# Gathering the experts' rows from a rounded part and its remainder, one pass each, with the norm factor applied on the copy

## The chip, the core and the metric

The kernel runs on one core of a Trainium2 chip. The metric is the device time of one execution in microseconds. The core's engines work side by side, each on its own queue of instructions, and meet through semaphores: TensorE (PE; its weight loads are listed as PEld), VectorE (DVE), ScalarE (ACT), GpSimd (POOL), and SyncE (SP), which issues most of the DMAs.

## The reference

Two transformer-like blocks run one after the other on 256 tokens of width 1024, all in float32. The first has a gated attention and state-space mixer, a cross-attention and a convolutional feed-forward; the second has a recurrent and gated mixer and then the part that matters here, a mixture of 32 experts, followed by a final norm:

```python
h = h + hybrid_mixer(...)
h = h + hierarchical_moe(rms_norm_2(h, norm2_g), ...)   # router picks 2 of 32 experts per token
return rms_norm_2(h, final_g)

def rms_norm_2(x, g):
    return x * rsqrt(mean(x * x) + EPS) * g

# inside hierarchical_moe, for each expert e and its tokens' rows xblk:
hid = silu(xblk @ w_gate[e]) * (xblk @ w_up[e])
y_rows = hid @ w_down[e]         # weighed by the router and added back to the tokens' rows
```

Each expert has three 1024 x 512 matrices (6 MB), so the 32 experts' weights are 201 MB, all of which are read.

## The kernel before, in words

The dense layers run first, with their weights streamed through a ring of 512 KB units. The expert stage takes the experts two at a time, as 16 pairs of up to 64 tokens per expert. What follows names the lines of the kernel before.

**Loads.** A pair's weights are 12 loads of 1 MB: 8 for the gate and up matrices, 4 for the down matrices. 22 such loads (`HELD`) fit in SBUF at once. The first 22 are issued one by one near the end of the dense part (ACT's queue and `first_load` on SP, L495), each with a semaphore of its own. From then on SP issues wide loads of 2 MB (`wide_load`, L498), each into the place of two narrow ones, and before the n-th it waits until PE has used the loads that were there (`expert_used`, loop at L522). The very first wide load waits until PE has used two loads of pair 0. The last 2 MB are two narrow loads again. The final norm's gain, one row of 4 KB spread to all 128 partitions (512 KB), is loaded on SP's queue ahead of the last early load.

**Before the first pair.** PE turns the residual `x` (features on partitions) into token rows in four PSUM banks (`turn`, L2639), two token tiles by two halves of the width. ACT copies the four banks to `xres` (`residual_rows`, L1035): two early, then two small exps of the router, then two late, then one more exp. In the meantime DVE makes each token's norm factor `rstd`, then works through the router: group and expert selection (`pick`), the weights' sum (waits for ACT's last exp, `rt_exp`), each token's rank within its expert (needs a PE product), the gather matrix of pair 0 (`gather_matrix`, L1872), the largest count per expert (L1882) and from it the number of rounds (L1894). ACT, DVE and PE read that number before they enter the expert loop.

**A pair.** `gather` (L2717) multiplies the token rows by a matrix that has one column for each of the pair's 2 x 64 slots. Its entries are `rstd` where the token sits in that slot, and 0 elsewhere. So the product picks rows, turns them back to features on partitions, and applies the norm factor: 8 feature tiles by 2 token tiles, 16 float32 matmuls of 128x128 by 128x128. ACT evicts the lower four feature tiles times the norm's gain (`gathered_lower`, L1062), DVE the upper four (`gathered_upper`). Then come the gates and ups (64-wide halves of the array for the two experts), the silu and product, a turn of the hidden rows, the downs, the weighing by the router, and `scatter`, which adds the rows back into the PSUM banks. PE's order is written by hand (`experts_of_round` under `block.tensor`): gates of pair p, gather of pair p+1, hidden turn of p, scatter of p-1, downs of p. For the last two pairs the order differs: gates of the last pair, downs of the one before it, scatter, then the last downs.

`scatter` and the dense layers already use products in a rounded float32 (`fp32r`): an operand is held as a rounded part and the remainder, and each part takes one pass through the array. The recorded PE shapes print these as f32. A float32 product appears as two records, each with its own weight load; an `fp32r` product as one.

Of the kernel before, what the change touches and what calls it, by code (L numbers as in the profile page):

```python
# [14 lines left out]
P = 128  # L15
# [151 lines left out]
def program(nc, dram, out):  # L167
    with ExitStack() as ctx:
# [9 lines left out]
        before = sb("before", [P, P])  # L178
        mask_le = sb("mask_le", [P, 3, P])
        half_ones = sb("half_ones", [P, 2])  # L180
        head_sel = sb("head_sel", [MH, MH, P])
# [5 lines left out]
        rt = sb("rt", [P, 24])  # L187
        rb = sb("rb", [P, T])
        bbd = sb("bbd", [P, 2, 4, P])
        w_r = sb("router_weights", [P, KT, 36])[:]  # L190
        b_r = sb("router_bias", [P, 36])[:]
        powers = sb("turn_powers", [P, 2, 2, STILES])[:]
        ptmp = sb("turn_products", [P, 6, STILES])[:]
        arena_at = nc.sbuf_base + -nc.sbuf_base % 32
# [98 lines left out]
        xres = view(0, TT, D)  # L293
# [12 lines left out]
        gat = view(3328, TT, 2 * CAP)  # L306
# [10 lines left out]
        final_row = bbd[:].rearrange("p a b c -> p (a b c)")  # L317
# [18 lines left out]
        expert_in = [sem(f"expert_in{i}") for i in range(HELD)]  # L336
# [51 lines left out]
        tok_sums, xres_ready, final_in = sem("token_sums"), sem("residual_rows"), sem("final_gain_in")  # L388
# [78 lines left out]
        def _(sp):  # L467
# [27 lines left out]
            def first_load(s):  # L495
                sp.dma_start(held[s], one_load(s)).then_inc(expert_in[s], 16)

            def wide_load(n):  # L498
                sp.dma_start(wide[n % WIDE_HELD][:], experts[n]).then_inc(expert_in[2 * (n % WIDE_HELD)], 16)

            def last_loads():
                for n in range(LOADS - 2, LOADS):
                    sp.dma_start(held[n % HELD], one_load(n)).then_inc(expert_in[n % HELD], 16)
# [81 lines left out]
        def _(act):  # L585
# [320 lines left out]
            for j in range(FT):  # L906
# [13 lines left out]
                if j in EARLY_LOADS:  # L920
                    s = EARLY_LOADS[j]
                    act.dma_start(held[s], one_load(s)).then_inc(expert_in[s], 16)
# [9 lines left out]
            act.dma_start(held[19], one_load(19)).then_inc(expert_in[19], 16)  # L932
# [92 lines left out]
            for s in (8, 9, 6):  # L1025
                act.dma_start(held[s], one_load(s)).then_inc(expert_in[s], 16)
            weights_high(UNIT_AT["out2", 4] + 1)
            head_squares(1)
            act.dma_start(held[18], one_load(18)).then_inc(expert_in[18], 16)
# [87 lines left out]
            act.wait_ge(scales, 9)  # L1117
# [7 lines left out]
        def _(dve):  # L1125
# [689 lines left out]
            link(rsqrt(TT))  # L1815
# [39 lines left out]

            dve.wait_ge(rt_exp, TT + 1)
# [110 lines left out]
            dve.wait_ge(final_in, 16)  # L1967
            for i in (1, 2):
                dve.wait_ge(tok_sums, 5 + i + 1)
                some = slice((i // 2) * 512, (i // 2) * 512 + 512)  # L1970
                tt_(result[:, i % 2, some], ybank[i % 2][i // 2][:], final_row[:, some], ALU.mult).then_inc(y_gained, 1)
            token_scale(5).then_inc(scales, 1)
            dve.wait_ge(scales, 9)
            for tt, c in ((0, 0), (1, 1)):
                some = slice(c * 512, c * 512 + 512)
                stt(result[:, tt, some], ybank[tt][c][:], rstd[:, tt:tt + 1], final_row[:, some], ALU.mult, ALU.mult
# [4 lines left out]
        def _(pe):  # L1981
# [733 lines left out]
            pe.wait_ge(xres_ready, 4)  # L2715
# [226 lines left out]
```

## Time and profile before

| | |
|---|---|
| median of three runs | 1107.66 us (1104.63 to 1108.14) |
| the profiled execution's own time | 1107.08 us |
| its span, first to last instruction | 1105.4 us |
| PE busy | 1082.7 us (98%) |
| DVE, ACT busy | 617.5 us (56%), 402.2 us (36%) |
| DMA, whole span | 302.62 MB, mean 274 GB/s |
| expert stage, first gather to the end | 658.3 to 1105.4 us |

A profile's times are microseconds from the span's start. A busy PE is a PE with matmul records open, which overlap, since their ends are modelled. The cost of a run of equal matmuls is therefore read from the distance between starts, and not from the mean duration of one.

### The profile page before, as it was taken

To read this page: it belongs to the slowest core of one execution; us is meant where nothing else is said; L and a number is where in the kernel's file an instruction comes from. 1 tells how busy PE (TensorE), PEld (TensorE's weight loads), DVE (VectorE), ACT (ScalarE), POOL (GpSimd) and SP (SyncE) were. 2 spreads that over 40 slices of the span, in tenths; PEclk is the share of its full clock that TensorE was granted. 3 is DMA by queue.
4 is the path that set the end of the run, shared out by engine and by line. 5 is a ranking of instruction groups with operands and counts; after the bars stand their busy time and mean duration, and the time that the engine had idled before them with its cause. 6 is when DMAs were issued, how large, how long until landed. Compare 5 with 4: busy or idle time off the path is not lost.

```text
span 1105.4 us, 17516 instructions
## 1 busy us (share of the span) xinstructions
PE 1082.7 (98%) x7004; PEld 801.5 (73%) x7004; DVE 617.5 (56%) x1249; ACT 402.2 (36%) x652; POOL 6.0 (1%) x21
## 2 busy tenths in 40 slices
PE   9999999999999999999999999999999999999996
PEld 6988778998899999999799994444444444444442
DVE  4999997777568888887978762221111111111112
ACT  6522336466355554546676331111111111111112
POOL 2000000000000000000000000000000000000000
PEclk9999999999999999999999989999999999999998
DMA  8544323544245767776544598999999999999994
GB/s 301 172 161 145 102 89 114 172 172 134 76 153 174 231 231 242 240 255 193 186 138 131 215 405 371 426 429 427 427 426 428 428 427 428 427 427 427 427 427 165
DMA packets 44883, 302.62 MB, mean 274 GB/s; under 512 B 5248, under 2 KB 6400, under 8 KB 30976
## 3 DMA queue, kind: packets, MB, share of 16 engines
q1 hardware_dynamic: 41616, 287.59, 67.0%
q10 hardware_dynamic: 3184, 13.87, 3.5%
q8 instruction: 58, 0.95, 0.3%
q14 instruction: 25, 0.20, 0.1%
HBM read 300.39 MB, written 1.05 MB: 273 GB/s over the span
## 4 chain that ended last, share of the span: by engine, by line
PE 91%; DVE 4%; ACT 2%; issue 1%; DMA 1%; SPq 0%; ACTq 0%; DVEq 0%
PE psum L1989 90%; DMA ring<-in_stream 1%; DVE w_low L1143 1%; ACT w_high L653 1%; DVE arena L1143 1%; PE psum L2773 1%; DVE rt L1146 0%; PE psum L2779 0%; DVE x L1143 0%; DVE h L1146 0%; SPq L469 0%; SPq L472 0%; DVE h_low L1143 0%; DVE h_low L1146 0%; DVE arena L1140 0%
## 5 line engine op out<-in xcount | busy, mean ns | idle before, releaser
L1989 PE MATMUL psum<-experts_held,arena 128*64 128x512 f32 x1536 | 333.6, 593 | 2.2 <-DVE scatter_turned L1139 1.0
L1989 PEld LDWEIGHTS psum<-experts_held,arena 128*64 128x64 f32 x1536 | 111.2, 137 | 212.0 <-issue 211.1
L1143 DVE TENSOR_TENSOR w_low<-ring,w_high 128x1024 fp32r<-128x1024 f32 x150 | 180.4, 1219 | 35.7 <-ACT w_high L653 35.0
L653 ACT CAST w_high<-ring 128x1024 fp32r<-128x1024 f32 x150 | 154.5, 1047 | 63.1 <-DMA ring<-in_stream 54.9
L1989 PE MATMUL psum<-h_high,w_high 128*128 128x256 f32 x528 | 133.0, 287 | 3.9 <-ACT arena L736 1.8
L1989 PE MATMUL psum<-h_low,w_high 128*128 128x256 f32 x528 | 131.0, 283 | 0.0
L1989 PE MATMUL psum<-y_high,w_high 128*128 128x256 f32 x480 | 123.1, 285 | 0.5 <-issue 0.3
L1143 DVE TENSOR_TENSOR arena<-arena,psum 128x512 f32<-128x512 f32 (+1 forms) x31 | 19.3, 631 | 182.4 <-ACT arena L1072 181.6
L1989 PE MATMUL psum<-y_low,w_high 128*128 128x256 f32 x480 | 119.6, 283 | 0.0
L1989 PEld LDWEIGHTS psum<-h_high,w_high 128*128 128x128 f32 x528 | 101.2, 192 | 6.2 <-ACT arena L736 2.0
L1989 PEld LDWEIGHTS psum<-h_low,w_high 128*128 128x128 f32 x528 | 101.2, 192 | 0.2
L1989 PEld LDWEIGHTS psum<-arena 128*128 128x128 f32 (+2 forms) x704 | 81.7, 186 | 21.1 <-issue 16.9
L1989 PE MATMUL psum<-arena 128*128 128x128 f32 (+5 forms) x704 | 92.9, 297 | 1.4 <-ACT arena L634 0.7
L1989 PEld LDWEIGHTS psum<-y_high,w_high 128*128 128x128 f32 x480 | 92.0, 192 | 0.8 <-issue 0.7
L1989 PEld LDWEIGHTS psum<-y_low,w_high 128*128 128x128 f32 x480 | 90.7, 192 | 0.1
L1072 ACT ACTIVATE arena<-psum 128x512 f32<-128x512 f32 x16 | 9.6, 597 | 211.9 <-PE psum L1989 211.9
L1989 PE MATMUL psum<-y_high,w_low 128*128 128x256 f32 x480 | 85.9, 283 | 0.0
L1146 DVE SCALAR_TENSOR_TENSOR yg_low_part<-psum,arena,yg_high_part 128x512 fp32r<-128x512 f32 x32 | 24.0, 750 | 100.7 <-ACT yg_high_part L1081 93.7
L1989 PE MATMUL psum<-h_high,w_low 128*128 128x256 f32 x528 | 79.8, 283 | 0.0
L1989 PEld LDWEIGHTS psum<-h_high,w_low 128*128 128x128 f32 x528 | 70.6, 192 | 0.0
L1989 PEld LDWEIGHTS psum<-y_high,w_low 128*128 128x128 f32 x480 | 70.4, 192 | 0.0
L1989 PE MATMUL psum<-h,ring 128*128 128x256 f32 x256 | 57.2, 381 | 0.0
(269 smaller groups left out, 1262.4 us busy)
## 6 DMA issues: line engine op xcount, KB each, us to landing
experts_held<-in_experts SPq DMA_DIRECT2D x84, 2048.0 KB, 27.2
ring<-in_stream SPq DMA_DIRECT2D x180, 512.0 KB, 3.5
experts_held<-in_experts ACTq DMA_DIRECT2D x12, 1024.0 KB, 7.3
experts_held<-in_experts SPq DMA_DIRECT2D x12, 1024.0 KB, 12.7
x<-in_xT SPq DMA_DIRECT2D x2, 512.0 KB, 7.7
out_y<-experts_held SPq DMA_DIRECT2D x4, 256.0 KB, 3.1
arena<-in_memT SPq DMA_DIRECT2D x1, 512.0 KB, 8.8
bbd<-in_ssm_b SPq DMA_DIRECT2D x1, 512.0 KB, 11.7
```

Source lines behind the costliest of these rows:

```text
L653: act.copy(wh[:, high_slot(m)], ring[:, n_ % RING]).then_inc(hi_ready, 1)
L1072: act.activation(hx, psum[4][:], ACT.Silu).then_inc(silu_done, 1)
L1143: return dve.tensor_tensor(o, a, b, op)
L1146: return dve.scalar_tensor_tensor(out=o, in0=a, scalar=s1, in1=b, op0=op0, op1=op1)
L1989: return pe.matmul(o, a, b, start=start, stop=stop, skip_group_check=True)
L2773: ins = pe.transpose(psum[4][:, f * P:f * P + P], hx[:, f * P:f * P + P], ident[:])
```

## The change

The token rows are no longer held as float32 `xres`. ACT multiplies each bank by the token's `rstd` as it copies it, and writes the result rounded (`xres_high`, fp32r). DVE then computes the same product again, subtracts the rounded part and writes the remainder (`xres_low`, fp32r). The gather matrix becomes plain 0 and 1, in fp32r. `gather` runs over both parts: 32 one-pass matmuls in place of 16 float32 ones. DVE's remainders stand in its order at two places: those of the lower half of the width before its wait for the last exp, those of the upper half after the first gather matrix and before the count.

```diff
 residual_rows(i), ACT:
-                act.copy(xres[:, i % 2, (i // 2) * 512:(i // 2) * 512 + 512], ybank[i % 2][i // 2][:]
-                         ).then_inc(xres_ready, 1)
+                act.mul(xres_high[:, i % 2, (i // 2) * 512:(i // 2) * 512 + 512], ybank[i % 2][i // 2][:],
+                        rstd[:, i % 2:i % 2 + 1]).then_inc(xres_ready, 1)
...
+            act.wait_ge(scales, 9)
             residual_rows(0)
             residual_rows(1)
...
 DVE:
+            def residual_lows(c):
+                some = slice(c * 512, c * 512 + 512)
+                for tt in range(TT):
+                    dve.wait_ge(xres_ready, 2 * c + tt + 1)
+                    stt(xres_low[:, tt, some], ybank[tt][c][:], rstd[:, tt:tt + 1], xres_high[:, tt, some].bitcast(F32),
+                        ALU.mult, ALU.subtract).then_inc(xres_low_ready, 1)
+            residual_lows(0)
             dve.wait_ge(rt_exp, TT + 1)
...
                         ins = ts(gat[:, tt, CAP * e:CAP * e + CAP], slots[:],
-                                 rank[:, tt, bass.ds(first_column + e, 1)], ALU.is_equal, rstd[:, tt:tt + 1],
-                                 ALU.mult)
+                                 rank[:, tt, bass.ds(first_column + e, 1)], ALU.is_equal)
...
             gather_matrix(0)
+            residual_lows(1)
             dve.wait_ge(rank_done, 2)
...
 gather(r, p), PE:
-                    for tt in range(TT):
-                        if bank == 0:
-                            pe.wait_ge(g_ready, total(r, TT * PAIRS, TT * p + tt + 1))
-                        for k in range(4 * bank, 4 * bank + 4):
-                            c = (k % 4) * 2 * CAP
-                            ins = mm(dbank[bank][:, c:c + 2 * CAP], xres[:, tt, k * P:k * P + P], gat[:, tt],
-                                     tt == 0 and k % 4 == 0, tt == 1)
+                    for rows, ready in ((xres_high, xres_ready), (xres_low, xres_low_ready)):
+                        for tt in range(TT):
+                            if r is None and p == 0:
+                                pe.wait_ge(ready, 2 * bank + tt + 1)
+                            if bank == 0 and rows is xres_high:
+                                pe.wait_ge(g_ready, total(r, TT * PAIRS, TT * p + tt + 1))
+                            for k in range(4 * bank, 4 * bank + 4):
+                                c = (k % 4) * 2 * CAP
+                                ins = mm(dbank[bank][:, c:c + 2 * CAP], rows[:, tt, k * P:k * P + P], gat[:, tt],
+                                         rows is xres_high and tt == 0 and k % 4 == 0, rows is xres_low and tt == 1)
```

Before, PE waited for all four copies ahead of the first gather; now it waits part by part.

The remainders need 8 KB more per partition. They get it from constants and buffers that are no longer used by then (`mask_le`, `head_sel`, `rb`, `bbd`). `bbd` was also where the final gain lay; that is now two halves of 256 KB, loaded much later, behind the wide load n = 35 on SP's queue:

```diff
-            sp.wait_ge(if_done, 1)
-            sp.dma_start(final_row, bass.AP(tensor=dram["final_g"].tensor, offset=0, ap=[[0, P], [1, D]])
-                         ).then_inc(final_in, 16)
             sp.wait_ge(y_rows, 4)
             sp.wait_ge(lg_done, 1)
             first_load(21)
...
+                if n == WIDE_HELD + 24:
+                    for c in range(2):
+                        sp.dma_start(final_halves[c][:], bass.AP(tensor=dram["final_g"].tensor, offset=512 * c,
+                                                                 ap=[[0, P], [1, 512]])).then_inc(final_in, 16)
```

The narrow loads of a pair of places now share one semaphore (11 in place of 22, and one for the very last load). So in the first turn PE waits for both narrow loads of a place before it uses the first of them:

```diff
                 if n % 2 == 0:
-                    pe.wait_ge(expert_in[s], total(r, 16 * IN_WIDE[w % WIDE_HELD], 16 * (w // WIDE_HELD + 1)))
-                elif r is None and n < HELD:
-                    pe.wait_ge(expert_in[s], 16)
+                    pe.wait_ge(expert_in[w % WIDE_HELD], total(r, 16 * IN_WIDE[w % WIDE_HELD], 16 * (w // WIDE_HELD + 2)))
                 elif n == LOADS - 1:
-                    pe.wait_ge(expert_in[s], total(r, 16, 32))
+                    pe.wait_ge(last_in, total(r, 16, 16))
```

## Rows read from the trace of the kernel before

**Rows 1.** Page, the chain that ended last, share of the span by engine

```profile
PE 91%; DVE 4%; ACT 2%; issue 1%; DMA 1%; SPq 0%; ACTq 0%; DVEq 0%
```

**Rows 2.** Windows; columns stretch, length, busy us by engine, PEclk, DMA share, GB/s

```profile
666.30:1080.00 413.70, 411.94 (x2162) 191.53 (x2160) 79.60 (x205) 54.68 (x119) 0.00 (x0) 1.00 1.00 426
```

**Rows 3.** Instructions of L499 between 1036 and 1038, one wide load

```profile
L499 SPq DMA_DIRECT2D experts_held<-in_experts x1: 328/328/328, 1036.8 to 1036.8; - x1
  PEld psum L1989: 0.2, 1
DMA to landing us min/median/max: 42.4/42.4/42.4
```

**Rows 4.** Timeline near 1079; columns start, us, instruction, idle before and releaser

```profile
1079.18 0.20 PEld L1989 LDWEIGHTS psum<-experts_held,arena 128*64 128x64 f32 x4 [0.20 <-DMA experts_held<-in_experts]
```

**Rows 5.** Windows of 1 us where the early loads end, and near the stage's end

```profile
664.00:665.00 1.00, 1.00 (x8) 0.36 (x6) 0.97 (x5) 0.00 (x0) 0.00 (x0) 1.00 0.20 82
...
669.00:670.00 1.00, 1.00 (x8) 0.35 (x6) 0.00 (x0) 0.00 (x0) 0.00 (x0) 1.00 1.00 426
...
1088.00:1089.00 1.00, 1.00 (x8) 0.33 (x6) 0.00 (x0) 0.00 (x0) 0.00 (x0) 1.00 0.02 8
```

**Rows 6.** Timeline from the row copies to the first wide load

```profile
652.02 1.07 ACT L1037 COPY arena<-psum 128x512 f32<-128x512 f32 x2 [5.80 <-PE psum L1989]
...
653.02 0.72 DVE L1143 TENSOR_TENSOR arena<-arena 128x16 f32<-128x16 f32 x4
...
655.07 1.07 ACT L1037 COPY arena<-psum 128x512 f32<-128x512 f32 x2 [1.18 <-PE psum L1989]
...
656.28 0.17 DVE L1139 TENSOR_SCALAR arena<-arena 128x2 f32<-128x2 f32 x1 [2.54 <-ACT arena L1059]
...
657.60 0.98 DVE L1140 TENSOR_SCALAR arena<-slots,arena,rstd 128x64 f32<-128x64 f32 x4
658.29 3.81 PE L1989 MATMUL psum<-arena 128*128 128x128 f32 x32
...
660.43 0.14 DVE L1894 CAST rounds<-arena 1x1 int32<-1x1 f32 x1
...
661.40 1.14 ACT L1065 ACTIVATE arena<-psum,cols 128x128 f32<-128x128 f32 x4 [5.15 <-DVE rounds L1894]
...
662.59 13.95 PE L1989 MATMUL psum<-experts_held,arena 128*64 128x512 f32 x64 [0.49 <-ACT arena L1065]
...
666.28 10.63 SPq L499 DMA_DIRECT2D experts_held<-in_experts  x4
```

**Rows 7.** Groups of ACT and DVE by shape (busy us, mean ns), and one timeline row

```profile
L1037 ACT COPY arena<-psum 128x512 f32<-128x512 f32 x4 | 2.1, 589 | 7.0 <-PE psum L1989 7.0
...
L1083 ACT ACTIVATE yg_high_part<-psum,arena 128x512 fp32r<-128x512 f32 x15 | 10.3, 687 | 1.7
...
L1139 DVE TENSOR_SCALAR arena<-arena 128x64 f32<-128x64 f32 x3 | 0.6, 183 | 0.0
...
769.82 1.55 DVE L1146 SCALAR_TENSOR_TENSOR yg_low_part<-psum,arena,yg_high_part 128x512 fp32r<-128x512 f32 x2 [6.20 <-ACT yg_high_part L1081]
```

**Rows 8.** Timeline of PE: a dense layer, router logits, one pair's gather

```profile
589.31 1.12 PE L1989 MATMUL psum<-h_high,w_low 128*128 128x256 f32 x8
...
636.72 1.87 PE L1989 MATMUL psum<-router_weights,x 128*128 128x36 f32 x16
...
756.48 3.84 PE L1989 MATMUL psum<-arena 128*128 128x128 f32 x32
```

**Rows 9.** DMA issues (KB each, us to landing); a window at the kernel's start

```profile
bbd<-in_final_g SPq DMA_DIRECT2D x1, 512.0 KB, 17.0
...
4.00:6.00 2.00, 2.00 (x10) 1.77 (x9) 0.25 (x2) 0.92 (x2) 1.61 (x5) 1.00 1.02 327
```

**Rows 10.** Windows of 1 us where the granted clock falls

```profile
648.00:649.00 1.00, 1.00 (x6) 1.00 (x6) 0.72 (x5) 0.00 (x0) 0.00 (x0) 0.50 0.97 410
...
1097.00:1098.00 1.00, 0.00 (x0) 0.00 (x0) 0.90 (x6) 0.00 (x0) 0.00 (x0) 1.00 0.00 0
1098.00:1099.00 1.00, 0.00 (x0) 0.00 (x0) 0.86 (x6) 0.00 (x0) 0.00 (x0) 0.63 0.00 0
```

More of the change, by code:

```diff
@@ L187, in program @@
         rt = sb("rt", [P, 24])
+        masks_at = nc.sbuf_base + -nc.sbuf_base % 32
+        mask_le = sb("mask_le", [P, 3, P])
+        head_sel = sb("head_sel", [MH, MH, P])
         rb = sb("rb", [P, T])
         bbd = sb("bbd", [P, 2, 4, P])
+        before_at = nc.sbuf_base + -nc.sbuf_base % 32
+        before = sb("before", [P, P])
         w_r = sb("router_weights", [P, KT, 36])[:]
@@ L193, in program @@
         ptmp = sb("turn_products", [P, 6, STILES])[:]
+        assert nc.sbuf_base >= before_at + 4 * 512
         arena_at = nc.sbuf_base + -nc.sbuf_base % 32
@@ L291, in program @@
         w_if = bbd[:].rearrange("p a b c -> p (a b c)")[:, 0:KT * 36].rearrange("p (k c) -> p k c", k=KT)
-        xres = view(0, TT, D)
+        xres_high = rounded("residual_rows_high", 0, [P, TT, D])
+        xres_low = rounded("residual_rows_low", 0, [P, TT, D], masks_at)
+        assert masks_at + 4 * TT * D <= before_at
         lg = view(2384, TT, 36)
@@ L305, in program @@
         wall = view(3064, TT, MAXR * NE + 4)
-        gat = view(3328, TT, 2 * CAP)
+        gat = rounded("gather_matrix", 3328, [P, TT, 2 * CAP])
         scw = view(3584, TT, 2 * CAP)
@@ L335, in program @@
         landed = [sem(f"landed{i}") for i in range(RING)]
-        expert_in = [sem(f"expert_in{i}") for i in range(HELD)]
+        expert_in, last_in = [sem(f"expert_in{i}") for i in range(WIDE_HELD)], sem("last_expert_in")
         expert_used = sem("expert_used")
@@ L387, in program @@
         rounds_ready = sem("rounds_ready")
-        tok_sums, xres_ready, final_in = sem("token_sums"), sem("residual_rows"), sem("final_gain_in")
+        xres_low_ready = sem("residual_rows_low_in")
+        tok_sums, xres_ready, final_in = sem("token_sums"), sem("residual_rows_high_in"), sem("final_gain_in")
         w_r_gained = sem("router_weights_gained")
@@ L495, in first_load @@
             def first_load(s):
-                sp.dma_start(held[s], one_load(s)).then_inc(expert_in[s], 16)
+                sp.dma_start(held[s], one_load(s)).then_inc(expert_in[s // 2], 16)
             def wide_load(n):
-                sp.dma_start(wide[n % WIDE_HELD][:], experts[n]).then_inc(expert_in[2 * (n % WIDE_HELD)], 16)
+                sp.dma_start(wide[n % WIDE_HELD][:], experts[n]).then_inc(expert_in[n % WIDE_HELD], 16)
             def last_loads():
-                for n in range(LOADS - 2, LOADS):
-                    sp.dma_start(held[n % HELD], one_load(n)).then_inc(expert_in[n % HELD], 16)
+                sp.dma_start(held[(LOADS - 2) % HELD], one_load(LOADS - 2)).then_inc(expert_in[(WIDE - 1) % WIDE_HELD], 16)
+                sp.dma_start(held[(LOADS - 1) % HELD], one_load(LOADS - 1)).then_inc(last_in, 16)
             sp.wait_ge(op_low, KT)
@@ L921, in _ @@
                     s = EARLY_LOADS[j]
-                    act.dma_start(held[s], one_load(s)).then_inc(expert_in[s], 16)
+                    act.dma_start(held[s], one_load(s)).then_inc(expert_in[s // 2], 16)
             weights_high(UNIT_AT["v2", 2] + 1)
@@ L931, in _ @@
             act.wait_ge(scales, 8)
-            act.dma_start(held[19], one_load(19)).then_inc(expert_in[19], 16)
+            act.dma_start(held[19], one_load(19)).then_inc(expert_in[9], 16)
             for i in range(TT):
@@ L1025, in _ @@
             for s in (8, 9, 6):
-                act.dma_start(held[s], one_load(s)).then_inc(expert_in[s], 16)
+                act.dma_start(held[s], one_load(s)).then_inc(expert_in[s // 2], 16)
             weights_high(UNIT_AT["out2", 4] + 1)
             head_squares(1)
-            act.dma_start(held[18], one_load(18)).then_inc(expert_in[18], 16)
+            act.dma_start(held[18], one_load(18)).then_inc(expert_in[9], 16)
             operand_high(yh[:, 0:2], headed32[:, 0:2], 2)
@@ L1116, in _ @@
                                ).then_inc(tok_sums, 1)
-            act.wait_ge(scales, 9)
+            act.wait_ge(scales, 10)
             for tt, c in ((1, 0), (0, 1)):
@@ L1814, in _ @@
             link(ts(ms[:, 0:TT], xb.bank(("rank", 0))[:, 128:128 + TT], -0.5 / D, ALU.mult, -0.5 * EPS, ALU.add))
-            link(rsqrt(TT))
+            rsqrt(TT).then_inc(scales, 1)
+            dve.wait_ge(scales, 9)
             dve.wait_ge(lg_done, 1)
@@ L1966, in _ @@
             last_weighed_low(n_rounds)
-            dve.wait_ge(final_in, 16)
+            dve.wait_ge(final_in, 32)
             for i in (1, 2):
```

12 lines of the change are left out of this document (4 added, 8 removed).

## The prediction, on record before the changed kernel ran

> **What bounds the kernel now.** I read the chain of waits first: TensorE (PE) holds 91% of it [rows 1], which invites the thought that any PE time saved is time saved. The windows by stage correct that. Over the 413.7 us from the first wide load to 1080 the DMA share is 1.00 at 426 GB/s, while PE is busy 411.9 us of the same stretch [rows 2]. The expert stage is bound twice over, so the question is which of the two arrives late where it ends. One 2 MB load answers it: issued at 1036.8, landed 42.4 us later, at 1079.2, and somebody waited for it [rows 3]. The timeline shows who: PE's weight load at 1079.18 sat 0.20 us for that landing [rows 4]. So PE lived on the 22 loads held before the stage and had used up that lead exactly there. From 1079.18 to the end there is no gather, only downs, scatters and the final norm: 26.2 us that the change leaves alone. The loads behind it are no matter: the DMA share is 0.02 by 1088 [rows 5], a few us before PE comes to the last one. The end is therefore the landing of the load issued at 1036.8, plus 26.2 us.
>
> That landing is set by when the stream of wide loads starts. The DMA share drops to 0.20 at 664 and is 1.00 again at 669 [rows 5]: the early loads are in and the queue runs empty until the first wide load, at 666.28 [rows 6], which waits until PE has used the first two loads of pair 0. After that the queue has no gap [rows 2]. Whatever delays 666.28, or adds bytes behind it, moves the end one for one; what makes PE faster behind it buys only more waiting.
>
> **The start of the stage.** How 666.28 comes about is in [rows 6]. ScalarE (ACT) copies the last two row blocks at 655.07 and an exp follows; VectorE (DVE) has waited 2.54 us for that exp and goes on at 656.28; six operations later it writes the gather matrix (657.60, 0.98 us), then the count and the chain to the number of rounds, whose cast starts at 660.43. ACT has waited 5.15 us for the rounds and starts evicting the gathered rows at 661.40; PE, 0.49 us idle, starts the gates at 662.59 and SP its load 3.69 us later. The gather's own end is not in that chain.
>
> **The change, part by part.**
>
> *Row copies with a factor, rounded.* ACT's two late copies of 0.589 us become scaled, rounded writes. The same form (from PSUM, 128x512 to fp32r, a scale per row) takes 0.687 [rows 7]: 2 x 0.10 = 0.2 us later for the exp. The factor is made ahead of the routing operations that fill DVE until 653.74, and these use it, so the new wait for it holds up nothing. The two early copies (652.02) are followed by two short exps and then idle time until 655.07.
>
> *Remainder, first half.* Two DVE operations; the nearest row has two of the same form in a row at 1.55 [rows 7]. They stand where DVE idles those 2.54 us, and their inputs are there by about 653.4. Cost 0; without that cover, 1.55.
>
> *Gather matrix without the factor.* The four take 0.98, 0.245 each; a 128x64 operation with no per-row scalar takes 0.183 [rows 7]. So the gain lies between 0 and 4 x 0.06 = 0.25. I take 0.2, and it cancels ACT's 0.2.
>
> *Remainder, second half.* The same 1.55 us, but placed between gather matrix and count. Queued behind it on DVE is the whole chain to the rounds, for which ACT waits, then PE, then SP's first wide load. Nothing covers it: **+1.55 us** on 666.28 (0.7 at the least, if one of the two slipped into a gap; 1.9 with ACT's 0.2 and no gain on the matrix).
>
> *Gather.* 16 fp32 products, recorded as 32 pairs of weight load and matmul, become 32 one-pass products. No row has a one-pass product with 128 columns. Now 32 records take 3.84 us, (3.84 - 0.28)/31 = 0.115 each. Sixteen records with only 36 columns take 1.87, (1.87 - 0.29)/15 = 0.105; one-pass records with 256 columns (1.12 - 0.28)/7 = 0.120 [rows 8]. A record with a 128x128 weight load of its own thus costs 0.105 to 0.120, whether 36 or 256 columns stream behind it. As many records, as many weight loads: 32 x 0.11 = 3.5 us against 3.7. From below, 1.9 us, were the 0.120 proportional to columns; from above 7.4, were 128 columns in one pass no cheaper than two fp32 records. I take 3.5, by both near rows. Off the path either way so long as PE is not slower by more than 0.08 us a pair: the landing comes 2.78 later and PE 1.55, which leaves 1.2 us over 15 gathers.
>
> The Trainium skill (FP8 and Floating Point Precision, TensorE Precision Notes) has true FP32 as four passes. By that rule alone half the passes make half the gather, 1.9 us. Its TensorE: Matmul & The Clock Gate, section LDWEIGHTS, prices a weight load by its columns at P/1.2 ns, which speaks against this change: an estimate of 32 x 107 ns = 3.4 us. The 36-column records agree with the second.
>
> *Final gain.* The 512 KB load stood ahead of the last early load of the stage, 17.0 us to landing [rows 9]; its bytes were over before the queue ran empty at 664, so they cost nothing. Now two halves go out behind wide load 35, into the full queue: 0.524 MB at 426 GB/s [rows 2] = **+1.23 us** on every later landing. The packets become 2 KB. At the kernel's start, with rows of 1 KB and 4 KB in flight, a full share moved 327 GB/s [rows 9], which makes 1.6; the lower end is 1.2, since no byte disappears. Its issue is two entries on SP's queue, which is ahead of need there.
>
> *Semaphores.* In the first turn a pair of narrow loads is waited for as a whole. All of them are about in by 664 [rows 5], when PE is at the first load of pair 0, issued long before, so 0; a wait that did bite would show at 662.59.
>
> **Sum.** 1.55 + 1.23 = 2.78 us, with no PE term. The profiled execution took 1107.08 us (span 1105.4 and 1.7 around it), 0.6 under the median of the runs: **1109.8 us**. Own range: 0.7 + 1.2 to 1.9 + 1.6, so 1109.0 to 1110.6, and 1108 to 1111 with the spread of a run.
>
> **Rivals.**
>
> A. *PE is the bound after all.* The chain's 91% speaks for it. If landings followed PE's pace, the lower bound of the gather would save 15 x 1.8 = 27 us: 1107.1 + 1.6 - 27 = 1081.7. Against it: a DMA share of 1.00 over 400 us [rows 2] and a PE that already waits for a landing. 0.05. The rule of four passes, in the Trainium skill's FP8 page (FP8 and Floating Point Precision), would be this rival's half of the gather.
>
> B. *Slower: one pass at 128 columns is not cheap.* If each product costs two fp32 records, the gather takes 7.4, PE loses 3.7 a pair and, having no lead left at 1079, bounds the stage: 1.55 + about 1.1 at the first gather + 15 x 3.7 = 58 us, 1165. It decides from +0.08 us a pair; at 0.120 a record it is +0.16 x 15 + 1.55 = 4.0, 1111.0. For: no row below 256 columns exists in this form. Against: the 0.105 of the 36 columns. 0.15 for the large case, 0.05 for the small.
>
> C. *The clock falls in the new pause.* PE ends the first gather near 661.8 and now waits until about 664.1: 2.3 us, formerly 0.49. In the final norm PE is idle at 1097 with the clock at 1.00, and in the next us it falls to a mean of 0.63; and at 648 it is 0.50, the 1.2 GHz level, behind matmuls of 1 and 36 columns [rows 10]. At 1.2 GHz the 3.69 us to SP's first wide load are up to 7.4: up to +3.7, so 1112 to 1113.5. Against: the same row of 1097 shows that a pause need not do it at once. 0.17.
>
> The Trainium skill's section on HAM oscillation (TensorE: Matmul & The Clock Gate) tells of waits between bursts of matmuls that bring the slower level back. By that rule this case is likelier than 0.17; the 0.49 us before the gates, which left the clock alone, decides nothing on a pause five times as long.
>
> D. *Less than the sum*: the second remainder or the bytes find a gap I don't see, 1105 to 1108. 0.08.
>
> **Numbers.** Forecast 0.50, A 0.05, B 0.20, C 0.17, D 0.08. About 0.3%, 3.3 us, is what a measurement of this kernel can tell from no change, so the forecast (+0.25%) lies just inside. Of its 0.50 three quarters stay within, with D 0.45 or so; slower gets the other 0.12, C and B: 0.49; faster A and a scrap, 0.06. The range 1105.5 to 1114 leaves out A and the large B.
>
> **What would show it.** Right: the cast of rounds about 1.5 us later against the start of the gather matrix; the first wide load at 667.8; two 256 KB loads in a stretch of 426 GB/s; 32 gather records of about 0.11 us; PE waits for expert landings growing towards the end. Wrong: gather records of 0.06 us with a shorter span (A); records over 0.12 and no PE wait for a landing (B); a granted clock of 0.50 between 662 and 670 (C).

## The result, and the profile after

The changed kernel takes 1110.98 us (median of 20 runs, 1108.13 to 1113.32) against 1106.30 us for the kernel before (20 runs, 1103.94 to 1108.98). The ratio is 1.0042, 95% interval 1.0033 to 1.0051, which is +4.65 us (3.65 to 5.64). It is slower by a little more than the 0.3% at which the prediction drew its line: 1109.8 us was forecast, +0.25%.

The profiled execution took 1109.63 us (span 1107.9). Its chain of waits, as shares of the span by engine, answers to [rows 1]:

```profile
PE 85%; DMA 5%; DVE 5%; ACT 2%; issue 1%; SPq 1%; ACTq 0%; DVEq 0%
```

PE's share has dropped from 91% to 85% and the time still rose: such a share says who was on the chain, not what would shorten it. The stretch from the first wide load to the landing for which PE waits, and that wait, answer to [rows 2] and [rows 4] (windows: stretch, length, busy us of PE, PEld, DVE, ACT, POOL, granted clock, DMA share, GB/s):

```profile
667.50:1081.80 414.30, 410.96 (x2159) 190.63 (x2155) 76.27 (x205) 54.74 (x119) 0.00 (x0) 1.00 1.00 426
```

```profile
1081.80 0.20 PEld L2007 LDWEIGHTS psum<-experts_held,arena 128*64 128x64 f32 x4 [0.81 <-DMA experts_held<-in_experts]
```

It is the same picture, later: the DMA share is 1.00 for 414.3 us (412.9 before, 666.28 to 1079.18), PE waits 0.81 us for a landing 2.62 us later than before, and the rest to the end takes 26.1 us (26.2 before). The start of the stage, in the timeline (start, us, engine, instruction, idle before it), answers to [rows 6]:

```profile
649.77 3.82 PE L2007 MATMUL psum<-ident,x 128*128 128x128 f32 x32
...
653.65 1.24 ACT L1044 ACTIVATE residual_rows_high<-psum,rstd 128x512 fp32r<-128x512 f32 x2
...
654.86 0.21 ACT L1067 ACTIVATE arena<-arena 128x2 f32<-128x2 f32 x1
655.09 1.40 DVE L1154 SCALAR_TENSOR_TENSOR residual_rows_low<-psum,rstd,residual_rows_high 128x512 fp32r<-128x512 f32 x2
...
656.41 0.16 DVE L1147 TENSOR_SCALAR arena<-arena 128x2 f32<-128x2 f32 x1
...
657.72 0.74 DVE L1147 TENSOR_SCALAR gather_matrix<-slots,arena 128x64 fp32r<-128x64 f32 x4
...
658.38 1.40 DVE L1154 SCALAR_TENSOR_TENSOR residual_rows_low<-psum,rstd,residual_rows_high 128x512 fp32r<-128x512 f32 x2
...
661.63 0.14 DVE L1912 CAST rounds<-arena 1x1 int32<-1x1 f32 x1
...
663.79 13.95 PE L2007 MATMUL psum<-experts_held,arena 128*64 128x512 f32 x64 [1.75 <-ACT arena L1073]
...
667.49 22.76 SPq L505 DMA_DIRECT2D experts_held<-in_experts  x6
```

From the gather matrix to the cast of the rounds it is 3.91 us (2.83 before); from the cast to the gates 2.16, as before; from the gates to the first wide load 3.70 (3.69). PE's pause before the gates grew from 0.49 to 1.75 us. One thing differs that the change did not bring: PE turned the rows in 3.8 us here, at full clock. The profile of before took 6.6 us for it, with the granted clock at 0.50 from 648 to about 654 ([rows 10]). First its turning and its window from 650 to 655, then the same window here:

```profile
648.65 6.61 PE L1989 MATMUL psum<-ident,x 128*128 128x128 f32 x32
```

```profile
650.00:655.00 5.00, 5.00 (x28) 5.00 (x27) 3.19 (x18) 1.85 (x7) 0.00 (x0) 0.55 1.01 421
```

```profile
650.00:655.00 5.00, 4.04 (x36) 3.85 (x35) 4.25 (x26) 3.29 (x10) 0.00 (x0) 1.00 1.02 428
```

The exp is therefore over at 655.07, and DVE, which waited 2.54 us for it before, does not wait. That matters below.

So the two profiles cannot simply be subtracted, and that the first wide load came at 667.49 where 667.8 was forecast is luck. The norm's sums (DVE's first operation on them, writing `ms`) start at 648.61 here and at 647.02 in the profile of before: 1.59 us that arose ahead of everything the change touches (the clock was 0.93 from 36 to 60 us here and 1.00 there). From the sums to the gates it is 15.18 us here and 15.57 there. Below, the start of the stage is therefore counted from the norm's sums.

One gather of the steady stage answers to [rows 8]:

```profile
757.53 1.11 PE L2007 MATMUL psum<-gather_matrix,residual_rows_high 128*128 128x128 f32 x8
758.47 1.06 PE L2007 MATMUL psum<-gather_matrix,residual_rows_low 128*128 128x128 f32 x8
759.37 1.06 PE L2007 MATMUL psum<-gather_matrix,residual_rows_high 128*128 128x128 f32 x8
760.26 1.06 PE L2007 MATMUL psum<-gather_matrix,residual_rows_low 128*128 128x128 f32 x8
761.15 0.63 PE L2791 MATMUL psum<-ident,arena 128*128 128x128 f32 x4
```

From 757.53 to the next product at 761.15 it is 3.62 us for 32 records, 0.113 each; before, 756.48 to 760.15, 3.67.

### The profile page after: what moved, and what is told of

The parts are those of the page before. It is cut to its first block, busy times and chain, and to the rows that moved or that the text cites. A ratio compares the mean times of both kernels' runs of the same rounds, so it can differ in the third digit from the quotient of the medians.

```text
span 1107.9 us, 17523 instructions
## 1 busy us (share of the span) xinstructions
PE 1081.1 (98%) x7004; PEld 799.5 (72%) x7004; DVE 616.7 (56%) x1253; ACT 402.7 (36%) x652; POOL 6.0 (1%) x21
## 4 chain that ended last, share of the span: by engine, by line
PE 85%; DMA 5%; DVE 5%; ACT 2%; issue 1%; SPq 1%; ACTq 0%; DVEq 0%
PE psum L2007 84%; DMA experts_held<-in_experts 4%; DMA ring<-in_stream 1%; DVE w_low L1151 1%; DVE arena L1151 1%; ACT w_high L660 1%; PE psum L2791 1%; DVE rt L1154 0%; DVE x L1151 0%; DVE h L1154 0%; PE psum L2797 0%; SPq L478 0%; SPq L475 0%; DVE residual_rows_low L1154 0%; DVE sq L1151 0%
## 5 line engine op out<-in xcount | busy, mean ns | idle before, releaser
L2007 PEld LDWEIGHTS psum<-h,ring 128*128 128x128 f32 x256 | 48.0, 190 | 8.0 <-issue 1.0
L1154 DVE SCALAR_TENSOR_TENSOR arena<-arena,cols 128x256 f32<-128x256 f32 x112 | 49.3, 481 | 7.4 <-ACT arena L909 4.3
```

The costliest lines, as they stand in the source:

```text
L1154: return dve.scalar_tensor_tensor(out=o, in0=a, scalar=s1, in1=b, op0=op0, op1=op1)
L2007: return pe.matmul(o, a, b, start=start, stop=stop, skip_group_check=True)
```

## The experiments

The theory behind the first runs: the end follows the landings, and the landings follow the first wide load plus the bytes in the stream; the second remainder and the final gain's place cost what they cost there. The rivals were that PE binds (A), that some other part of the change costs (the first remainder), and that the pause brings the clock down (C). Where a time is compared between kernels it goes by the ratio to the kernel before on the same chip.

**The kernel before, once more** (b_again; no edit).

> The kernel before, unchanged, for its executions' clocks and one more profile. Theory (cover depends on the clock): the profile of before had the granted clock at 0.50 from 648 to 654 us and that of the changed kernel had not, and only in the first does VectorE idle 2.54 us for the exp. So the executions of before fall into two groups by mean clock, some 0.003 apart, and the slower-clocked is 2 to 3 us longer; a profile without the fall has no such idle time and reaches its first wide load about 16.9 us after the router logits of tiles 5 to 7 begin, against 19.4 with it. Rival (cover always there): one group, and 19.4 us again.

Measured: 1.0001 (0.9989 to 1.0013). Its 12 runs span 1104.20 to 1109.42 us, and the mean clock orders them: 0.996 or more in those up to 1107.05, 0.995 or less in those from 1107.45. The profile taken had the half clock in the turning again. So the spread of some 5 us within one kernel goes with how much of an execution has the lower clock, and medians need many runs here; what before looks like without the fall in the turning was not caught.

**The final gain ahead of the wide loads** (a_gain_early).

```diff
+            sp.wait_ge(rounds_ready, 1)
+            for c in range(2):
+                sp.dma_start(final_halves[c][:], ...)      # the two halves, ahead of the wide loads
             for n in range(WIDE_HELD, WIDE):
...
-                if n == WIDE_HELD + 24:
-                    for c in range(2):
-                        sp.dma_start(final_halves[c][:], ...)
```

> The changed kernel with the two halves of the final gain issued ahead of the first wide load, where the DMA queue runs empty, instead of behind wide load 35. Theory: the bytes cost what they occupy of a full queue, 1.2 to 1.4 us; they go: 1.0042 becomes 1.0029 or 1.0030 of before. Rival (their 2 KB packets or their place cost more, 2.8 us): 1.0017. Rival (PE paces the stage): 1.0042 stays.

Measured: 1.0029 (1.0019 to 1.0039), 1.4 us less than the change as it is; the two intervals overlap, but the profile shows the same amount. From the first wide load to the landing that PE waits for:

```profile
667.40:1080.40 413.00, 410.76 (x2158) 190.70 (x2154) 76.32 (x205) 54.74 (x119) 0.00 (x0) 1.00 1.00 426
```

413.0 us, against 414.3 with the gain among the wide loads. The other profiles bear this out, if not to the last tenth (two runs below that begin the loads otherwise are left aside). Five without the gain there lie at 412.9 to 413.4. Of six with it, four lie at 414.3 to 414.5, one (a_high_only) at 413.2 and one (a_columns) at 415.2. The medians are 1.3 us apart, and that is the term. This profile also shows something else, behind PE's pause:

```profile
662.03 6.21 PE L2007 MATMUL psum<-experts_held,arena 128*64 128x512 f32 x20 [1.75 <-ACT arena L1073]
...
667.43 3.76 SPq L505 DMA_DIRECT2D experts_held<-in_experts  x2
```

```profile
663.00:664.00 1.00, 1.00 (x4) 0.24 (x2) 1.00 (x6) 0.28 (x1) 0.00 (x0) 0.50 0.70 250
...
665.00:666.00 1.00, 1.00 (x6) 0.39 (x4) 0.00 (x0) 0.00 (x0) 0.00 (x0) 0.50 0.01 4
```

The gates begin at full clock, it falls to 0.50 (1.2 GHz) behind the pause, and the first wide load comes 5.40 us after the gates, 1.7 later than the 3.70 of the profile of after. So rival C does occur, though the profile of after does not show it.

**The first remainder left out** (a_no_first_low; the second pass over that half of the width reads the rounded part again, so its remainder is missing from the product).

```diff
-            residual_lows(0)
             dve.wait_ge(rt_exp, TT + 1)
...
-    for rows, ready in ((xres_high, xres_ready), (xres_low, xres_low_ready)):
+    for rows, ready in ((xres_high, xres_ready), (xres_low if bank else xres_high, xres_low_ready)):
...
```

> The changed kernel without VectorE's first pair of remainders (lower half of the width); the gather's pass over them reads the rounded part again, so PE's work is the same and the remainder of that half is left out of the result. The prediction (VectorE's idle time covers them): 0, 1.0042 stays. Theory (no cover where the clock does not fall ahead of it): up to 1.4 us less, 1.0029 to 1.0036 over executions of both kinds, and in a profile without the fall the first wide load comes 1.4 us earlier after the router logits than the 19.1 of the changed kernel.

Measured: 1.0042 (1.0026 to 1.0058): nothing gained, as the prediction's 0 has it, though the interval leaves room for 1.3 us. All six executions have a mean clock of 0.995 or less, so they speak for executions with falls of the clock and hardly for the others. The row of DVE's wait in its profile, and the same row of a run that has both remainders (a_filled, below):

```profile
656.94 0.17 DVE L1147 TENSOR_SCALAR arena<-arena 128x2 f32<-128x2 f32 x1 [2.35 <-ACT arena L1067]
```

```profile
656.15 1.40 DVE L1154 SCALAR_TENSOR_TENSOR residual_rows_low<-psum,rstd,residual_rows_high 128x512 fp32r<-128x512 f32 x2
...
658.86 0.17 DVE L1147 TENSOR_SCALAR arena<-arena 128x2 f32<-128x2 f32 x1 [1.31 <-ACT arena L1067]
```

Both had half clock in the turning (6.3 and 6.5 us long). With the remainder DVE still waits 1.31 us for the exp, and the gather matrix starts 10.77 us after the norm's sums, 10.76 without: covered. The clock also fell behind the pause here (gates at 664.33, first wide load at 669.72, 5.39 us).

**Both remainders left out** (a_no_low; both second passes read the rounded part, so the product has no remainder; as many products as before).

```diff
-            residual_lows(0)
...
-            residual_lows(1)
...
-    for rows, ready in ((xres_high, xres_ready), (xres_low, xres_low_ready)):
+    for rows, ready in ((xres_high, xres_ready), (xres_high, None)):
...
```

> The changed kernel without either pair of remainders on VectorE; both of the gather's second passes read the rounded part again, PE's work is the same, and the remainder is left out of the result. The prediction: 1.4 us less (second pair alone), 1.0029. Theory: 2.0 to 2.8 us less, 1.0017 to 1.0024, and what is left over before is the final gain's 1.4 us. Rival (the gather's new form slows PE and PE ends late): 1.0042 stays.

Measured: 1.0002 (0.9991 to 1.0013), 4.4 us below the change and more than either theory gave. In its profile the cast comes 2.60 us after the matrix (3.91 with the second pair: the pair costs 1.31), PE's pause is 0.43 us and the first wide load 3.69 us behind the gates. So the pause and the fall behind it went with the second pair: that is 1.3 + 1.7 = 3.0 us in an execution where the clock falls as in a_gain_early. The remaining 1.4 us could be the first remainder in executions without the fall in the turning; no run here isolates that, and the interval, 1.2 us either way, is nearly as wide.

**Half the gather** (a_high_only; PE's pass over the remainder is left out, DVE still makes it).

```diff
-    for rows, ready in ((xres_high, xres_ready), (xres_low, xres_low_ready)):
+    for rows, ready in ((xres_high, xres_ready),):
...
```

> The changed kernel with the gather's passes over the remainder left out on TensorE (16 products a pair; VectorE still writes the remainder; the result lacks it). Gather 1.8 us instead of 3.6, so 27 us of PE time less over 15 pairs. Theory (the last expert landing sets the end): nothing of it shows, 1.0042 to 1.006 of before (the first gather ends sooner, so the pause ahead of the first gates grows and the clock falls in it at least as often), and PE waits for landings in most of the last pairs, some 25 us in sum. Rival (PE paces the stage): 0.980.

Measured: 1.0032 (1.0019 to 1.0045). A gather of 1.8 us in place of 3.6, fifteen times over, moves the time by no more than the intervals allow (1.1 us). The ratio lies below the 1.0042 to 1.006 expected, but its interval reaches into that range; 0.980 is far outside. The pause grew as expected, to 3.53 us, and the first wide load came 5.79 us after the gates: the clock had fallen. PE's waits for landings, in the table of waits over the span (sum us, times, longest):

```profile
PE psum L2007 <- DMA experts_held<-in_experts: 23.3, 20, 1.4
```

Most of the 27 us that PE saved became waiting; the profile of after has 1.6 us of such waits. Rival A is out.

**Half as much gather again** (a_three; a third pass, over the remainder once more, which the product then holds twice).

```diff
-    for rows, ready in ((xres_high, xres_ready), (xres_low, xres_low_ready)):
+    for rows, ready in ((xres_high, xres_ready), (xres_low, xres_low_ready), (xres_low, None)):
...
```

> The changed kernel with a third pass in each gather (the remainder twice; the result is off by that). Gather 5.4 us, 27 us of PE time more over 15 pairs. Theory (PE had no lead left where the last loads land): 22 to 27 us longer than the changed kernel, about 1135, and no PE wait for an expert landing any more. Rival (the DMA has room to spare for a slower PE): within 3 us of 1111.

Measured: 1.0243 (1.0217 to 1.0270), 1133.11 us, of two executions: 2.0% or 22 us above the change, where 15 x 1.8 = 27 us were added. In its profile PE waits for no landing in the stage. It has almost nothing to spare (windows of the stage):

```profile
700.00:900.00 200.00, 200.00 (x1102) 99.87 (x1100) 36.26 (x98) 25.88 (x56) 0.00 (x0) 1.00 1.01 427
900.00:1100.00 200.00, 198.95 (x1096) 99.85 (x1094) 34.20 (x92) 24.50 (x54) 0.00 (x0) 1.00 0.96 406
```

In the second half the DMA share is below 1.00: now the queue waits for PE to free its places. The stage is bound on both sides, as the prediction read it; less PE work gains nothing, more costs nearly its whole length.

**The pause filled** (a_filled; seven float32 products into an unused bank between the first gather and the gates).

```diff
                 gather(r, 0)
+                if r is None:
...
+                    for _ in range(7):
+                        mm(spot[:, 0:P], ident[:], ones[:], True, True)   # spot: a bank that nobody reads
```

> The changed kernel with 7 throw-away float32 products (some 1.6 us) between the first gather and the first gates, in the pause where PE waits for VectorE's remainder and count. Theory (the granted clock falls in that pause in part of the executions and doubles the time to the first wide load's release, 3.7 to 5.4 us): the profile shows 3.7 us from gates to wide load at clock 1.00; mean 0.8 to 1.2 us less, 1.0031 to 1.0035 of before; fewest executions at the lowest mean clocks. Rival (the two slow profiles were chance, or the products delay the gates): 1.0042 or more.

Measured: 1.0026 (1.0015 to 1.0037), 1.8 us less than the change, where 0.8 to 1.2 were expected; again the intervals overlap. In its profile PE goes from the filling to the gates with a gap of 0.1 us, and the load follows 3.70 us behind the gates, with the clock at 1.00:

```profile
664.35 1.77 PE L2007 MATMUL psum<-ones,ident 128*128 128x128 f32 x14
666.25 6.23 PE L2007 MATMUL psum<-experts_held,arena 128*64 128x512 f32 x28
...
669.95 0.33 SPq L505 DMA_DIRECT2D experts_held<-in_experts  x1
```

```profile
666.00:670.00 4.00, 3.87 (x20) 1.35 (x20) 2.23 (x9) 1.48 (x2) 0.00 (x0) 1.00 0.01 2
```

The executions' clocks agree: of the changed kernel's 20, five have a mean clock of 0.992 or less; of a_filled's 12, none. More work on PE made the kernel no slower and probably faster, which undoes the part that rival C names.

**Remainders out of the way** (a_reordered; both pairs behind the first gather matrix, ACT and DVE read the number of rounds after the first round instead of ahead of it, and the gain early; the computation is whole).

```diff
...
+            experts_of_round(None)
             act.wait_ge(rounds_ready, 1)
             n_rounds = act.value_load(rounds[0:1, 0:1], min_val=1, max_val=MAXR)
-            experts_of_round(None)
...
-            residual_lows(0)
             dve.wait_ge(rt_exp, TT + 1)
...
             gather_matrix(0)
+            residual_lows(0)
             residual_lows(1)
...
```

> The changed kernel with its three costs taken off the path and its new gather kept: both pairs of remainders behind the first gather matrix, ScalarE and VectorE read the number of rounds after the first round of experts instead of ahead of it (so the count is on nobody's way), and the final gain is loaded where the queue runs empty. Theory: remainders' 1.1 to 2.6, gain's 1.4 and the clock's fall go: 0.9990 to 1.0008 of before, and gates start 12.5 to 14.5 us after the norm's sums (before: 15.6, changed: 15.2 to 16.8). Rival (something else in the new gather costs): 1.002 or more.

Measured: 1.0001 (0.9988 to 1.0013). The gates start 13.67 us after the norm's sums (15.18 in the profile of after, 15.57 in that of before). The change's whole cost is gone, nothing more. With the gather's new form kept, that cost lies in where the added operations and the gain's load stand. The run also takes the count off the path, which the kernel before has on it, so it does not show that the remainders became free.

**The cost of a record by columns** (a_columns; 24 one-pass products, each with its own 128x128 weight load, for 64 to 512 columns, behind the whole kernel; one execution, so no ratio).

```diff
+            for _ in range(40):
+                mm(psum[5][:, 0:P], ident[:], ones[:], True, True)
+            for cols_ in (64, 128, 256, 384, 512):
+                for i in range(24):
+                    mm(psum[4][:, 0:cols_], xres_high[:, i % 2, (i % 8) * P:(i % 8) * P + P], xres_low[:, 1, 0:cols_], True, True)
+                for _ in range(16):
+                    mm(psum[5][:, 0:P], ident[:], ones[:], True, True)
```

> The changed kernel with bursts added at the end of TensorE's stream: 24 one-pass products each with 64, 128, 256, 384 and 512 columns, every product with a 128x128 weight load of its own, and float32 products between them. Theory (the weight load sets the floor): 64 and 128 columns about alike, 0.105 to 0.115 us a record; 256 columns 0.12; 512 columns 0.23. Rival (one pass is charged by columns): 64 columns 0.03, 128 columns 0.06. Rival (few columns are no cheaper than float32): 128 columns 0.22.

Measured, from the start of a burst to that of the products behind it (timeline; 24 records each):

```profile
1116.00 2.85 PE L2007 MATMUL psum<-residual_rows_low,residual_rows_high 128*128 128x64 f32 x24
1118.68 3.82 PE L2007 MATMUL psum<-ones,ident 128*128 128x128 f32 x32
1122.25 2.88 PE L2007 MATMUL psum<-residual_rows_low,residual_rows_high 128*128 128x128 f32 x24
1124.96 3.79 PE L2007 MATMUL psum<-ones,ident 128*128 128x128 f32 x32
1128.50 3.11 PE L2007 MATMUL psum<-residual_rows_low,residual_rows_high 128*128 128x256 f32 x24
1131.45 3.73 PE L2007 MATMUL psum<-ones,ident 128*128 128x128 f32 x32
...
1142.76 5.84 PE L2007 MATMUL psum<-residual_rows_low,residual_rows_high 128*128 128x512 f32 x24
1148.44 3.73 PE L2007 MATMUL psum<-ones,ident 128*128 128x128 f32 x32
```

(1118.68 - 1116.00)/24 = 0.112 us at 64 columns, 0.113 at 128, 0.123 at 256, 0.237 at 512. From 128 columns to 64 nothing is saved: a record that brings its own weights costs some 0.11 however few its columns (0.105 in the float32 rows of 36 columns, [rows 8]). That is why half the passes did not make half the gather.

Up to the added bursts this program is the changed kernel, so its profile shows the pause once more. It starts the gates behind the same 1.75 us, at half clock, and the first wide load follows 6.67 us after them, 3.0 more than the 3.70 of the profile of after:

```profile
663.54 8.77 PE L2007 MATMUL psum<-experts_held,arena 128*64 128x512 f32 x26 [1.75 <-ACT arena L1073]
...
670.21 0.33 SPq L505 DMA_DIRECT2D experts_held<-in_experts  x1
```

```profile
662.00:663.00 1.00, 0.00 (x0) 0.00 (x0) 0.34 (x3) 0.65 (x3) 0.00 (x0) 0.87 0.88 369
...
664.00:669.00 5.00, 5.00 (x14) 1.42 (x12) 1.67 (x9) 0.79 (x1) 0.00 (x0) 0.50 0.05 21
```

**An earlier first load, without the change** (b_start; the kernel before, number of rounds read late as in a_reordered, and the first 2 MB as two loads of 1 MB, each as soon as its place is free).

```diff
+                if n == WIDE_HELD:
+                    for half_ in range(2):
+                        sp.wait_ge(expert_used, half_ + 1)
+                        sp.dma_start(held[half_], one_load(HELD + half_)).then_inc(expert_in[half_], 16)
+                    continue
...
```

> The kernel before with an earlier start of the expert stage: ScalarE and VectorE read the number of rounds after the first round of experts, and the first wide load goes out as two narrow ones, each as soon as its place is used. Theory (both bound the stage): the landings come about 2.4 us earlier, PE only 0.6, so the end gains 0.4 to 0.8, 0.9993 to 0.9996, and PE no longer waits for a landing near the end. Rival (the landings alone set the end): 0.9978.

Measured: 0.9991 (0.9979 to 1.0003), not to be told from no change; the rival's 0.9978 lies just outside. One sign failed: PE still waits 0.40 us for the landing at 1078.78. The first load goes out 2.3 us earlier after the norm's sums than in the profile of before, but that landing comes only 0.4 us earlier. Behind the early start the queue moves 131 GB/s from 664 to 666 and 299 from 668 to 670. So of an earlier first load, in this form, some 1.9 us are lost in the queue.

**The same on top of the change, without remainders** (a_high_start; a_reordered's order, b_start's first loads, and the rounded part alone: the product lacks the remainder).

```diff
-            residual_lows(0)
...
-            residual_lows(1)
...
+    for rows, ready in ((xres_high, xres_ready),):
...
```

> The changed kernel with the rounded part alone (neither remainder nor second pass: the experts' input rows are rounded to one pass), the final gain loaded where the queue runs empty, the number of rounds read late, and the first wide load as two narrow ones. Theory: PE has some 25 us of lead, so the end follows the landings; they start about 4 us earlier than before: 0.9958 to 0.9972. Rival (the landings follow PE): 0.975.

Measured: 0.9979 (0.9969 to 0.9989), 1104.33 us: below both kernels, and by 2.3 us of the 3.1 to 4.6 expected. The first load starts at 662.38, but the queue comes back slowly:

```profile
662.00:664.00 2.00, 2.00 (x12) 0.69 (x10) 1.50 (x8) 0.00 (x0) 0.00 (x0) 1.00 0.82 272
664.00:668.00 4.00, 4.00 (x22) 1.32 (x20) 0.00 (x0) 0.00 (x0) 0.00 (x0) 1.00 0.88 258
```

```profile
PE psum L2012 <- DMA experts_held<-in_experts: 23.0, 20, 1.3
```

Four us at 258 GB/s instead of 426 are 1.6 us lost; the two loads of 1 MB go out at 662.38 and 664.42, and the next only at 667.52. PE waits 23.0 us for landings: the cheaper gather went into waiting, so the 2.3 us probably come from the loads' start. It leaves out part of the result, so it is no version to use.

**One more profile of before** (b_look; no edit).

> The kernel before once more, for one profile. If the granted clock stays at 1.00 through the turning of the rows (as in 12 of some 30 executions, by their mean clocks), the theory of a cover that depends on the clock expects no or a short VectorE wait for the exp, the gather matrix 8.0 to 9.0 us after the norm's sums instead of 10.6, and an execution of about 1104.5 us. If it falls there again, this run tells nothing new.

Measured: 1108.83 us, half clock in the turning again (0.50 from 649 to 655), DVE waiting 2.00 us for the exp. With b_start, which is the kernel before up to that point, all four profiles of before have it (waits of 2.00 to 2.54 us). The case without that fall was not caught.

## Why the prediction was nearly right, step by step

**The number.** The sum was +2.78 us and +4.65 was measured. The forecast of 1109.8 stood on one execution of 1107.08; on the 1106.30 of the 20 runs it would have been 1109.1, so 0.8 us of its nearness to 1110.98 is luck. The median lies above the prediction's own range of the sum (1109.0 to 1110.6).

**What sets the end: right.** a_high_only and a_three together show it: PE's saving became waiting, PE's extra work became time, and a later first wide load, or bytes behind it, moved the end. An earlier first load moved it less (b_start).

**Gather, 3.5 for 3.7 us and off the path: right.** 3.62 for 3.67. The floor that the 36- and 256-column rows suggested is there at 64 and 128 columns as well, so B and the column-proportional price are both refuted. The Trainium skill (TensorE: Matmul & The Clock Gate, section LDWEIGHTS) prices a weight load by its columns, 107 ns for 128 as an estimate by its formula; the 0.112 us measured agrees. By the count of passes alone that the Trainium skill gives for true FP32 (FP8 and Floating Point Precision, TensorE Precision Notes) the gather should have halved; here it did not, and the measurement decides.

**Row copies and gather matrix: right in size.** The gather matrix starts 10.77 us after the norm's sums where before it was 10.58, both with the fall in the turning: +0.19 for ACT's copies (0.2 forecast). The four matrix operations take 0.74 instead of 0.98 (0.2 forecast).

**Semaphores, 0: right.** The first gates waited for ACT (1.75 us), not for a landing.

**Second remainder, +1.55: right place, 0.24 too long.** 1.31 us by a_no_low. Copies, matrix and remainder together: +0.19 and 3.91 - 2.83 = +1.08, so 1.27 against the 1.55 forecast.

**Final gain, +1.23: right.** 1.3 us.

**First remainder, 0: right where there is cover, and the cover is not always there.** The step took DVE's 2.54 us wait as given. That wait was itself made by the half clock in the turning. With a fall, full (a_filled against a_no_first_low) or short (a_gain_early: turning 5.45 us, matrix at +9.15; a_high_start, without any remainder: 5.45 us and +9.14), the remainder costs nothing. Without a fall (the profile of after) it has no cover: DVE goes from it into the next operation with no wait, and the turning's further 1.6 us bring the matrix only to +9.11. In such executions it withholds up to 1.3 us. The executions' times point the same way. a_no_low and a_filled, both on one chip, have no fall behind the pause in their profiles and differ in the remainders. At a mean clock of 0.995 or less their medians are 1108.77 and 1110.24, 1.5 us apart, about the second pair; at 0.996 or more 1106.06 and 1108.28, 2.2 apart. This supports a cost of the first pair there and does not show it: the executions are 5 to 7 in each group, and a mean clock does not say where the clock fell.

**Where 2.78 became 4.65.** The measured terms make 1.27 + 1.3 = 2.6 us, below the interval's 3.65. What the sum lacked is mainly C: it was priced rightly in kind (up to +3.7 us; 1.7 to 3.0 where seen), but set as an alternative at 0.17, with nothing for it in the forecast, though it comes on top of the sum in some executions. Of five profiles with the bare pause (1.75 us in four, 3.5 in a_high_only), four had the fall behind it or from within it; the profile of after did not. Counted from the norm's sums to the end of the span, with the fall in the turning in all of them, the three profiles of before take 458.1 to 458.6 us, a_filled 460.9 and a_no_first_low, whose path is that of the change because the first remainder is covered, 462.5. That is +2.5 us without the fall behind the pause, as the measured terms have it, and +4.1 with it. Filling the pause took 1.8 us off the ratio, and 2.6 + 1.8 = 4.4 us lies inside the interval. In executions without either fall the first remainder may take its place: 2.6 + 1.3 = 3.9 us, an estimate, since no profile shows before in that case.

The Trainium skill's section on HAM oscillation (TensorE: Matmul & The Clock Gate) tells of waits between bursts of matmuls that bring the slower level back. Four profiles agree in kind, but the waits of that section are longer than this pause of 1.75 us (2.3 forecast), so it did not make C as likely as the prediction read it; the traces do. Since the intervals of a_filled and of the change overlap, this part is supported by profiles, clocks and a ratio, and not shown as tightly as the gain.

## What to carry to other kernels

Where a profile shows TensorE and the DMA both full, find the landing that somebody waits for and trace what started the transfer: a change is priced by what it does to that start and to the bytes behind it, whatever it does to the matmuls. A wait that is to hide new work must be asked what made it: if it was a fall of the clock, it may be there in some executions only. And when a change stretches a pause of TensorE ahead of the work that starts the transfers, the slower clock belongs in the sum as an addition, and a few products into an unused bank are a cheap test.

## What the runs showed of the hardware that was not expected

- The clock falls in different places from one execution to the next: from 36 to 60 us (mean 0.93 in after and b_look, 1.00 in before), from 648 to 655 in full (before, b_again, b_look), for some 3 us (a_gain_early) or not at all (after, a_three), and behind the pause. The programs of after and a_columns are the same up to 1100 us, and only the second fell in the turning and at the pause. Each fall is worth 1.5 to 3 us, and with them go the 5 us between the runs of one kernel.
- Where the fall at the pause shows differs too. After 1.75 us of pause the gates of a_gain_early began at full clock and fell to 0.50 within the next us; in a_columns (0.87 from 662 to 663) and a_high_only (0.50 from 663 to 665) it fell while PE was still idle. In the profile of after the same 1.75 us left the clock at 1.00.
- A queue that had run nearly empty moved 272 and 258 GB/s from 662 to 668, with two loads of 1 MB in front, and 427 GB/s in the steady stage (a_high_start).
